# Splitting the next weights first: the order of three jobs on VectorE in an expert phase

## The diff under test

In the DVE loop of the phase the low part of chunk n + 2 is moved from the last place to the first, and `build(n + 1)` ahead of `times(n - 1)`. The order becomes split, build, times. No instruction is added or removed, and the orders on PE, ACT, POOL and SP stay.

```
                 for ph_ in (ph.part(0, last), ph.part(last, 1)):
                     for rp, pair, half, lap in pairs_of(dve, ph_):
                         for j in range(2):
+                            split_next(ph_, rp, pair, half, j)
+                            if not (isinstance(rp, int) and rp == last and j):
+                                build(2 * rp + j + 1, 1 - j)
                             if not (isinstance(rp, int) and rp == 0 and j == 0):
                                 times(2 * rp + j - 1, 1 - j)
-                            if not (isinstance(rp, int) and rp == last and j):
-                                build(2 * rp + j + 1, 1 - j)
-                            split_next(ph_, rp, pair, half, j)
                 times(HALF_CHUNKS - 1, 1)
```

## The computation

```
u = jnp.take(expert_u, ic, axis=0)
a = jnp.einsum('td,thkd->thk', xc, u)
w = gc * jax.nn.gelu(a, approximate=False)
v = jnp.take(expert_v, ic, axis=0)
return jnp.einsum('thk,thkd->td', w, v)
```

## The kernel as it stood

| | us |
|---|---|
| median of 3 runs | 3585.7 |
| lowest, highest | 3582.51, 3586.82 |
| the profiled execution | 3586.82 |
| its span, first to last instruction | 3584.4 |

### One profiled run, no edit

One profiled execution on the slowest core, in us unless ns is written; L12 is line 12 of the kernel. 1 busy time (PEld: TensorE's weight loads), 2 busy tenths in 40 slices (PEclk: granted clock), 3 DMA queues, 4 the chain that ended last, 5 costly groups with the idle time before them and its releaser, 6 DMA issues.

```text
span 3584.4 us, 48021 instructions
## 1 busy us (share of the span) xinstructions
PE 3003.4 (84%) x18518; PEld 2646.4 (74%) x18518; DVE 2309.0 (64%) x3078; ACT 1371.9 (38%) x1347; POOL 498.3 (14%) x244
## 2 busy tenths in 40 slices
PE   1987537978986569855799999999877999999998
PEld 1776326867775558644699999888666999998887
DVE  5985555867645746445489787556554797874565
ACT  1433223434435134322344443444333444344443
POOL 0420001302200002000078100000000582000000
PEclk9999758989998789876899999999988999999999
DMA  6985204776543025420345566567543455665675
GB/s 232 344 277 177 78 0 147 268 241 229 205 158 117 0 98 185 152 71 1 132 166 184 200 217 216 189 240 283 203 141 111 166 181 189 224 221 188 238 275 201
DMA packets 146097, 640.20 MB, mean 179 GB/s; under 512 B 12057, under 2 KB 45889, under 8 KB 89409
## 3 DMA queue, kind: packets, MB, share of 16 engines
q1 hardware_dynamic: 127584, 572.12, 46.2%
q10 hardware_dynamic: 18400, 66.59, 5.1%
HBM read 604.04 MB, written 34.62 MB: 178 GB/s over the span
## 4 chain that ended last, share of the span: by engine, by line
PE 75%; DVE 14%; ACT 4%; DMA 4%; issue 3%; POOL 0%; DVEq 0%; SPq 0%; ACTq 0%
PE pp L436 19%; PE pp L438 10%; PE pp L547 7%; PE pp L548 7%; PE pp L549 7%; PE mz L614 6%; PE mz L616 6%; PE mz L617 6%; PE mz L590 2%; DVE ada_raw L1017 2%; PE mz L428 2%; DVE gsq L1078 2%; DMA ada_raw<-ada 1%; DVE w_lo L988 1%; ACT w_hi L737 1%
## 5 line engine op out<-in xcount | busy, mean ns | idle before, releaser
L988 DVE TENSOR_TENSOR w_lo<-raw,w_hi 128x2048 fp32r<-128x2048 f32 (+1 forms) x422 | 923.9, 2190 | 482.3 <-ACT w_hi L737 481.4
L737 ACT ACTIVATE w_hi<-raw 128x2048 fp32r<-128x2048 f32 (+1 forms) x486 | 894.5, 1841 | 511.2 <-DMA raw<-expert_v 366.1
L436 PE MATMUL pp<-hs,w_hi 128*128 128x512 f32 x2400 | 863.0, 404 | 123.2 <-DVE hs L1037 116.7
L438 PE MATMUL pp<-hs,w_lo 128*128 128x256 f32 x2400 | 678.5, 283 | 0.0
L436 PEld LDWEIGHTS pp<-hs,w_hi 128*128 128x128 f32 x2400 | 459.1, 191 | 243.6 <-DVE hs L1037 120.7
L547 PE MATMUL pp<-hs,w_hi 128*128 128x256 f32 x2048 | 584.8, 286 | 0.0
L548 PE MATMUL pp<-hs,w_hi 128*128 128x256 f32 x2048 | 579.3, 283 | 0.0
L549 PE MATMUL pp<-hs,w_lo 128*128 128x256 f32 x2048 | 579.1, 283 | 0.0
L1506 POOL TENSOR_TENSOR w_lo<-raw,w_hi 128x2048 fp32r<-128x2048 f32 x64 | 319.2, 4999 | 1224.3 <-ACT w_hi L737 1224.3
L438 PEld LDWEIGHTS pp<-hs,w_lo 128*128 128x128 f32 x2400 | 461.1, 192 | 0.0
L436 PE MATMUL pp<-us,w_hi 128*128 128x512 f32 x960 | 351.8, 409 | 107.2 <-DVE us L1089 74.5
(11 more groups left out here) (245 smaller groups left out, 3219.9 us busy)
## 6 DMA issues: line engine op xcount, KB each, us to landing
raw<-expert_u SPq DMA_DIRECT2D x128, 1024.0 KB, 4.9
raw<-expert_v SPq DMA_DIRECT2D x128, 1024.0 KB, 4.9
raw<-ffn_in SPq DMA_DIRECT2D x88, 1024.0 KB, 4.9
raw<-ffn_down SPq DMA_DIRECT2D x64, 704.0 KB, 4.1
ada_raw<-ada ACTq DMA_DIRECT2D x76, 512.0 KB, 5.4
ada_raw<-ada ACTq DMA_DIRECT2D x22, 1024.0 KB, 6.3
raw<-out_w SPq DMA_DIRECT2D x16, 1024.0 KB, 4.9
raw<-hgrn SPq DMA_DIRECT2D x16, 1024.0 KB, 4.9
```

Of the source, the lines that this page charges most:

```text
L436: mm(outp, w_hi[:, slot, a:a + P], rhs[:, k0 + k].rearrange("p a t -> p (a t)"), start=(k0 + k == 0), stop=False, skip_group_check=True)
L438: last = mm(outp[:, 0:T], w_lo[:, slot, a:a + P], rhs[:, k0 + k, 0, :], start=False, stop=(k0 + k == last_k), skip_group_check=True)
L737: f(w_hi[:, slot, 0:n], raw[:, slot, 0:n], ACT.Copy).then_inc(hi_ready, 1)
L988: v.tensor_tensor(w_lo[:, slot, 0:n], raw[:, slot, 0:n], w_hi[:, slot, 0:n].bitcast(F32), ALU.subtract)\
```

## On the chip

New time over old: 1.0262, so slower.

| | before | after |
|---|---|---|
| median, us | 3586.26 (4 runs) | 3678.38 (4 runs) |
| lowest, highest | 3582.51, 3588.03 | 3677.20, 3683.89 |
| the profiled execution | 3586.82 | 3682.94 |
| its span | 3584.4 | 3680.8 |

The ratio is 1.0262 (95% interval 1.0244 to 1.028): the change makes the kernel slower by 92 us between medians and by 96.4 between the spans. Timed again beside the kernel before on another occasion, in more rounds, the ratio was 1.0282 (1.0257 to 1.0307).

What follows compares the result with a forecast made beforehand. PE was taken to bound the phases at 7.193 us a step before the change. The sum 3586.8 + 98.8 + 5.6 + 2 = 3693.2 us, with the median 1.1 lower, gave 3692 us, range 3677 to 3712, or to 3735 with weights later.

Steps and rivals of the forecast that it cites:

- What bounds the phase: In both phases PE alone sets the pace, 7.193 us a step, and DVE's low part is not late.
- The ring: ACT split, DVE split, build, times, gate_copy, gelu, next ACT split: 8.86 us a step, 98.8 us for two layers.
- PE's idle time: In both phases PE would idle 1.67 us a step, at spread.
- Late weights, 5.6 us: Weights behind a gate spill reach ACT's split 0.4 us late, 14 times in two layers: 5.6 us, between 0 and 19.
- the rival that gave them a whole transfer more: Weights land one transfer (4.4 us) after the gate spill, 2.8 us late, 14 times: 39 us, 3725 in all; chance 0.15.
- The clock at the seam, 2 us: Behind the phase PE's gap grows from 2.87 to about 7 us, lengthening the slow matmuls: 2 us, between 0 and 4.
- The clock in the phase: PE's idling in each step brings the lower clock in the phases: up to 350 us more, about 4045; chance 0.05.
- The rival's own sum: One slow stretch of nine matmuls a step costs PE 1.8 us, nearly all paid for by its idle 1.67 us.

Runs made afterwards that it cites:

- e1: The changed kernel with times ahead of build on DVE (split, times, build); ratio 1.0002 to the kernel before, median 3583.84 us.
- e4: The changed kernel with ACT's gate_copy a step later (n - 2 in place of n - 1); ratio 0.9995 to the kernel before, median 3582.31 us.
- e5: The changed kernel with gelu(n) ahead of gate_copy(n - 1) on ACT; ratio 1.0181 to the kernel before, median 3653.65 us.
- e6: The changed kernel with the one_i instruction of every build issued twice; ratio 1.0404 to the kernel before, median 3732.87 us.
- e9: The changed kernel as it is, timed again beside the kernel before in more rounds; ratio 1.0282, median 3684.75 us.

## Review

### Why the prediction was right, and where it was off

- **What bounds the phase.** PE at 7.193 us a step, and no low part late. e1 to e4 all run at that pace (phases of 228.5 and 228.6 us), so this held.
- **The ring.** Expected 8.86 us a step, seen 8.85. Expected 49.4 us a layer, seen 49.15 and 49.20. e4 opens the ring and takes all of it away, e5 and e6 take a known piece out and put one in, and the step follows by that piece (8.37 and 9.58 us). This is shown, not only argued. PE's idle time was expected at 1.67 us a step and is 1.52.
- **Late weights, 5.6 us.** This term was mis-sized: it was 0. The SP queue of the changed kernel at one gate spill, the landing of that spill, that of the weights behind it, and ACT's split that needs them:

```profile
2066.60 0.32 SPq L380 DMA_DIRECT2D gate_rows<-gate_out  x1
2066.97 1.40 SPq L368 DMA_DIRECT2D raw<-expert_u  x2
```

```profile
DMA to landing us min/median/max: 4.9/4.9/4.9
```

```profile
DMA to landing us min/median/max: 7.0/7.0/7.0
```

```profile
2075.80 1.92 ACT L737 ACTIVATE w_hi<-raw 128x2048 fp32r<-128x2048 f32 x1
```

  Nothing had been issued for 8 us ahead of this spill. It lands in 4.9 us (the prediction guessed 5) and the weights at 2066.97 + 7.0 = 2074.0, 2.5 us after it. They are needed at 2075.80, so they are 1.8 us early. The tightest of the seven is the last, whose weights are the first of `expert_v`: issued at 2244.05, landed 8.5 us later, needed at 2252.89, 0.3 us early. No wait of ACT for weights stands in the waits of either phase. My 0.4 us late was put between the free queue and the median of the busy one; it should have been the free queue alone.

  The Trainium skill (DMA: Bandwidth & Descriptors, section Queues, rings and completion order) has a transfer's semaphore wait for the earlier writes of its DMA engine. The trace agrees in the order, as the weights land 2.5 us behind the spill. But they overlap with it, and so the rival that gave them a whole transfer more did not come true.
- **The clock at the seam, 2 us.** In the profiled execution it was 0.5. PE is idle for 6.59 us in place of 2.87, as expected (7). These are the first slow matmul behind the gap and the first at full pace, layer 0 and then layer 1:

```profile
2269.64 0.77 PE L614 MATMUL mz<-w_hi,w_split 128*128 128x512 f32 x1 [6.59 <-DVE w_split L1265]
...
2272.70 0.40 PE L616 MATMUL mz<-w_lo,w_split 128*128 128x512 f32 x1
```

```profile
3315.53 0.77 PE L614 MATMUL mz<-w_hi,w_split 128*128 128x512 f32 x1 [6.59 <-DVE w_split L1265]
...
3320.66 0.39 PE L614 MATMUL mz<-w_hi,w_split 128*128 128x512 f32 x1
```

  The slow stretch is 3.1 us long in layer 0 and 5.1 in layer 1. Before, it was 3.7 in both (2223.24 to 2226.96 and 3219.90 to 3223.62). Over the 0.23 us a matmul of full pace it costs 1.5 + 2.4 us for 1.7 + 1.7 before, 0.5 more. In e9, the same kernel, the stretches are 5.6 and 5.9 us long behind the same gap of 6.59 and cost 2.7 + 2.8, 2.1 more than before. So behind a longer gap the slow stretch was longer in three of four cases, as was guessed, and the term lies within its 0 to 4. What sets its length stays open.
- **The clock in the phase.** The rival had 0.05. The granted clock stayed at 1.00 with PE idle for 1.5 us a step. In e6, with waits of 2.2 us, it fell in some steps, and the ring did not feel it (last section). The rival's own sum, one slow stretch paid for by the idle time, is what e6 shows.
- **The total.** Forecast 3692 for 3678, 14 us too high. The late weights are 5.6 of it, the seam 1.5, the ring itself 0.5. Another 2.8 lie ahead of the phase in the profiled execution. The last 3.5 are that I took 1.1 us off for the median, and this kernel's median is 4.6 us under its profiled execution. These two are scatter, and no term of the sum.
- **The range.** The terms that the prediction names for it give about 3678 (6 and 7.6 off 3692) to 3707 (19 - 5.6 for the weights and 4 - 2 for the clock on top), and not the stated 3677 to 3712. The measured median lies at that lower edge, and it got there in part by the scatter and not by the shorter handovers that the edge was made of. e9's median of 3684.75 shows how far such medians move. That the median fell inside at its end was in part luck; that the phases grew by 98.4 us for 98.8 was not.

### What to carry to other kernels

Before an instruction with a wait is moved, write down the order of each engine that takes part and follow one ring round: the length of a ring divided by the number of steps that it spans is a lower bound for the step, whatever the busy shares are. An edit that leaves every instruction's cost as it was can halve the number of steps that a ring spans. If such a ring binds, look for a wait in it that may be a step older (e4), or for an instruction that need not stand inside it (e5); idle time of an engine inside it is not room for more work (e6).

### What the runs showed of the hardware that was not expected

In the changed kernel PE waits at `spread` for at most 1.5 us in a step of 8.85, and the granted clock is 1.00 throughout both phases. In e6 it waits for up to 2.2 us in a step of 9.58, and the granted clock of the phase is 0.94 in both layers, so it was at the lower of its two levels (1.2 GHz in place of 2.4) for part of it. The windows of e6, its wait at `spread`, 2030 to 2210 us, and three `spread` in a row:

```profile
2010.00:2280.00 270.00, 221.98 (x2031) 217.11 (x2030) 186.33 (x228) 80.80 (x84) 0.00 (x0) 0.94 0.46 164
3080.00:3350.00 270.00, 221.42 (x2038) 216.34 (x2036) 186.37 (x228) 80.79 (x84) 0.00 (x0) 0.94 0.46 163
```

```profile
PE mz L590 <- ACT gate_out L865: 30.7, 19, 2.2
```

```profile
2091.11 1.71 PE L590 MATMUL mz<-one_g,one_i 128*128 128x128 bf16 x24 [2.24 <-ACT gate_out L865]
2100.68 1.54 PE L590 MATMUL mz<-one_g,one_i 128*128 128x128 bf16 x24 [0.72 <-ACT gate_out L865]
2110.26 1.54 PE L590 MATMUL mz<-one_g,one_i 128*128 128x128 bf16 x24 [2.24 <-ACT gate_out L865]
```

Behind the wait of 2.24 us at 2091.11 the matmuls of the product start 0.21 us apart in place of 0.12 until 2095.7. PE comes 1.5 us later to the next `spread`, where it waits for 0.72 us in place of 2.24. Behind the wait at 2110.26 the pace is full, so not every such wait is followed by the lower clock.

It cost e6 nothing in the phase, since the ring has no PE in it and the slow product still fits into PE's idle time: 32 x 0.72 accounts for the growth.

And 1 MB written out to memory landed in 4.9 us on a free queue, against a median of 7.6 behind other transfers.
